# Receptance, query and gate for the own tokens only, and attention moved to earlier slots of a recurrence, in an eight-core kernel

## The chip, the cores and the metric

The kernel runs on all eight cores of one Trainium2 chip. The cores don't talk to each other: each computes the whole first block and the shared parts of the second, and finishes 32 of the 256 tokens. A time is the device time of the slowest core, in microseconds.

## What is computed

Two transformer blocks over 256 tokens of width 2048, in f32. The first block (`first_block`) is not touched. The second, cut to what matters here:

```python
def second_block(x, ...):
    h = rmsnorm(x, norm1_w[l])
    p = h @ w_in[l]
    z_rwkv, q, k, v = jnp.split(p, IN_SPLITS, axis=-1)
    y_rwkv = rwkv7_bidir(z_rwkv, mu_prev[l], mu_next[l], ...)
    y_attn = axial_gqa(q, k, v, q_norm_w[l], k_norm_w[l])
    x = x + jnp.concatenate([y_rwkv, y_attn], axis=-1) @ w_out[l]
    h2 = rmsnorm(x, norm2_w[l])
    x = x + peer_ffn(h2, w_pq[l], sub_keys[l], u_tab[l], v_tab[l])
    return rmsnorm(x, normf_w)
```

`rwkv7_bidir` mixes each column of its part of `p` with the token before and the token after (`z + mu_prev * (zp - z) + mu_next * (zn - z)`), and runs a linear recurrence over the tokens forwards and backwards. Receptance r reads the state, so it is needed only where an output is wanted. Its gate g comes from a sigmoid and a small product. `axial_gqa` is attention with 16 query heads and 4 key and value heads. So a core needs r, q and the gate for its 32 tokens (r and gate with a neighbour on either side, for the mixing), but keys, values, decays and rates for all tokens that its recurrence passes.

## The kernel before

**The projection `h @ w_in[l]`.** The weights are cut into 42 units of 128 output columns (`STAGES`, "w_in2"), each of two blocks of 1024 elements per partition (512 KB). SyncE loads block n into `wring`, a ring of four, once the low part of block n - 4 is made (L413). ACT writes its high bf16 part to `sring` (L438), VectorE the low part (L779); of 20 late blocks POOL makes two in three (`POOL_BLOCKS`, L723). TensorE adds up high x high, high x low and low x high (L1401 to L1403), 48 matmuls for a unit. `take_z` empties the bank (L1088 with mixing; L1086 for attention's units), ACT scales (L557) and VectorE adds the neighbours (`shift_z`, L963 and L966). TensorE has two banks, so it can be two units ahead of `take_z`.

Units 0 to 19 are the low-rank inputs, keys and values of the recurrence, 256 tokens wide. Units 20 to 27 are receptance, 32 to 39 queries, 40 and 41 the gate: 129 tokens wide (`z_span`), since every core's own tokens lie in its second half. 28 to 31 are attention's keys and values. VectorE's other work for the recurrence (decay sums, keys, rates) is tied to unit numbers in `take_z`; the lora products (L1513) and the products for the norm of the keys (L1523, L1531) run in `between(u)`.

**The recurrence** takes five slots of 64 tokens, in `ORDER` 0, 1, 3, 2, 4. Slots 2 and 4 (the fourth and fifth to run) hold own tokens. In each slot, triangles (L1618), products of pairs masked by VectorE (L1212, L1213), an inverse by five iterations (levels) of small f32 matmuls (L1659), with copies by ACT (L638, L641), subtractions by VectorE (L1218) and masks by POOL (L753), then the right side, u (L1727, copied in L1229), and the new state or the output. Units 30 to 41 run inside the slots, one in each level of the first two slots and in two of the third (`late_unit`). `attention(g, l)` puts a step of attention into level l of slot number g (from 0) on each engine: squares and means at (2, 2) to (2, 4), rope at (3, 0) and (3, 1), scores and exponentials at (3, 2) and (3, 3), transposes, bonus and mix at (4, 0) to (4, 3).

**The tail.** `w_tail` holds 32 tiles of 1 MB in seven places: 16 for the output projection (`out_tile`) and 16 for the queries of `peer_ffn` (`query_tile`), both at L1589, unsplit f32 with 32 stationary columns in four column groups. Tile p is asked for when tile p - 7 is used (L427); tile 6 waits for the third slot's state. Tiles 0 to 2 are used at (4, 4), 3 and 4 later in that slot, 5 to 7 between the steps of the group norm, 8 to 15 once the recurrence's output is there (L1273). Then come the norm of the own tokens, the query tiles, the choice of experts and the gathers of table rows.

Attention's output uses tiles 0 to 7, the recurrence's 8 to 15, in one PSUM bank; `residual` adds x to it (L1612).

The order on each engine is that of the code; engines wait for one another through semaphores.

## Time and profile before

| | us |
|---|---|
| three runs | 1745.97, 1746.25, 1748.25 |
| median | 1746.25 |
| profiled execution | 1750.12 |
| its span, slowest core (core 4) | 1748.3 |
| spans of the eight cores | 1731.7 to 1748.3 |
| TensorE busy | 1505.7 (86%) |
| VectorE busy | 970.4 (56%) |
| ACT busy | 706.9 (40%) |
| POOL busy | 218.6 (13%) |
| mean granted TensorE clock, core 4 | 0.907 of full speed |

All rows come from core 4 in the profiled execution; times within it count from the span's start. Shares of the whole span mix stages with different limits, so the stretch of the second block up to the gathers, 1048 to 1541.5, is read by itself.

### The profile page before, as it was taken

How to read it: one execution, taken by the hardware profiler on the slowest of the kernel's cores; microseconds unless marked ns; L12 is line 12 of the kernel's file. 1: busy time of each engine (PE TensorE's matmuls, PEld its weight loads, DVE VectorE, ACT ScalarE, POOL GpSimd, SP SyncE). 2: the span in 40 equal slices, each digit the busy share in tenths (PEclk: the TensorE clock that was granted, in tenths of full speed). 3: DMA queues.
4: the chain of work that ended last, by engine and by line, in shares of the span. 5: the costliest groups of instructions: out<-in, count | busy, mean ns of one | idle time of the engine just before them, and what ended most of it. 6: DMA issues, size and time to landing. Idle time of an engine off the chain costs nothing.

```text
span 1748.3 us, 35600 instructions; the slowest of 8 cores (1731.7 to 1748.3 us)
## 1 busy us (share of the span) xinstructions
PE 1505.7 (86%) x15706; PEld 1264.9 (72%) x15706; DVE 970.4 (56%) x1352; ACT 706.9 (40%) x998; POOL 218.6 (13%) x190
## 2 busy tenths in 40 slices
PE   7999999999999999999999998986898798633233
PEld 6888888888888888788888887876788684200000
DVE  5565786665565565454454546788655551243433
ACT  4444644455555555344444444655344251110000
POOL 0000001210000000000001000015533210043332
PEclk9999999999999999999999998997899898555555
DMA  7765545666666666566666667345333318979997
GB/s 216 250 195 175 175 156 188 199 199 203 202 201 202 202 202 203 174 201 201 201 204 199 201 201 247 111 164 175 126 114 117 129 27 276 346 255 338 340 338 288
DMA packets 85034, 355.74 MB, mean 203 GB/s; under 512 B 9232, under 2 KB 11664, under 8 KB 72336
## 3 DMA queue, kind: packets, MB, share of 16 engines
q1 hardware_dynamic: 71856, 277.42, 50.2%
q0 software_dynamic: 9216, 67.11, 11.1%
q10 hardware_dynamic: 3808, 8.93, 1.6%
q8 instruction: 124, 2.03, 0.5%
q14 instruction: 30, 0.25, 0.0%
HBM read 353.16 MB, written 0.26 MB: 202 GB/s over the span
## 4 chain that ended last, share of the span: by engine, by line
PE 71%; DMA 13%; DVE 9%; issue 3%; ACT 3%; POOL 0%; SPq 0%; ACTq 0%; POOLq 0%; DVEq 0%
PE ps L1401 20%; PE ps L1403 19%; PE ps L1402 19%; DMA arena<-in_u_tab,arena 5%; PE ps L1659 4%; DMA arena<-in_v_tab,arena 4%; DMA hbuf<-in_w_tail 2%; DVE sring L779 2%; DMA wring<-in_w_in 2%; DVE arena L1342 1%; ACT sring L438 1%; PE ps L1589 1%; PE ps L1399 1%; PE ps L1513 1%; DMA xT<-in_x 1%
## 5 line engine op out<-in xcount | busy, mean ns | idle before, releaser
L779 DVE TENSOR_TENSOR sring<-wring,sring 128x1024 bf16<-128x1024 f32 x440 | 539.1, 1232 | 494.9 <-ACT sring L438 494.1
L1401 PE MATMUL ps<-hbuf,sring 128*128 128x256 bf16 (+1 forms) x2352 | 622.1, 269 | 23.6 <-DVE aux L1088 20.8
L438 ACT ACTIVATE sring<-wring 128x1024 bf16<-128x1024 f32 x454 | 474.0, 1052 | 389.0 <-PE ps L1403 365.0
L1402 PE MATMUL ps<-hbuf,sring 128*128 128x256 bf16 (+1 forms) x2352 | 621.8, 269 | 0.0
L1403 PE MATMUL ps<-hbuf,sring 128*128 128x256 bf16 (+1 forms) x2352 | 621.7, 269 | 0.0
L1401 PE MATMUL ps<-arena,sring 128*128 128x256 bf16 x1280 | 349.7, 273 | 4.0 <-DVE arena L939 4.0
L1402 PE MATMUL ps<-arena,sring 128*128 128x256 bf16 x1280 | 349.7, 273 | 0.0
L1403 PE MATMUL ps<-arena,sring 128*128 128x256 bf16 x1280 | 349.6, 273 | 0.0
L1401 PEld LDWEIGHTS ps<-hbuf,sring 128*128 128x128 bf16 x2352 | 233.7, 99 | 57.3 <-DVE aux L1088 24.1
L1403 PEld LDWEIGHTS ps<-hbuf,sring 128*128 128x128 bf16 x2352 | 233.6, 99 | 24.0
L1402 PEld LDWEIGHTS ps<-hbuf,sring 128*128 128x128 bf16 x2352 | 233.6, 99 | 24.0
L1809 PE MATMUL ps<-arena 128*32 128x512 f32 x256 | 58.9, 1025 | 138.8 <-DVE arena L1346 100.6
L1809 PEld LDWEIGHTS ps<-arena 128*32 128x32 f32 x256 | 6.9, 141 | 191.5 <-DVE arena L1346 128.6
L1401 PEld LDWEIGHTS ps<-arena,sring 128*128 128x128 bf16 x1280 | 125.5, 98 | 19.0 <-DVE arena L939 4.3
L1403 PEld LDWEIGHTS ps<-arena,sring 128*128 128x128 bf16 x1280 | 125.6, 98 | 14.8
L1402 PEld LDWEIGHTS ps<-arena,sring 128*128 128x128 bf16 x1280 | 125.5, 98 | 14.7
L1342 DVE CUSTOM_DVE_ANT_0 arena<-arena 128x2048 f32<-128x2048 f32 x32 | 73.4, 2292 | 101.2 <-DMA arena<-in_u_tab,arena 100.7
L1659 PE MATMUL ps<-arena 64*64 64x64 f32 x2400 | 83.9, 228 | 19.8 <-DVE arena L1213 11.2
L1659 PEld LDWEIGHTS ps<-arena 64*64 64x64 f32 x2400 | 79.2, 143 | 27.4 <-issue 14.7
L687 ACT ACTIVATE arena<-arena 128x4 f32<-128x4 f32 x8 | 1.6, 205 | 178.2 <-DVE arena L1342 178.2
L714 POOL TENSOR_TENSOR aux<-xT 128x256 f32<-128x256 f32 x32 | 24.9, 777 | 379.3 <-DVE xT L809 379.3
L709 POOL MEMSET aux<- 128x256 f32 x2 | 0.6, 312 | 550.8 <-DVE aux L948 334.1
(364 smaller groups left out, 1227.2 us busy)
## 6 DMA issues: line engine op xcount, KB each, us to landing
wring<-in_w_in SPq DMA_DIRECT2D x172, 512.0 KB, 4.2
wring<-in_mlp_in SPq DMA_DIRECT2D x128, 512.0 KB, 4.1
wring<-in_mlp_out SPq DMA_DIRECT2D x128, 512.0 KB, 4.3
wring<-in_w_out SPq DMA_DIRECT2D x32, 512.0 KB, 4.2
wring<-in_w_tail SPq DMA_DIRECT2D x10, 1024.0 KB, 10.8
hbuf<-in_w_tail SPq DMA_DIRECT2D x10, 1024.0 KB, 15.2
sring<-in_w_tail SPq DMA_DIRECT2D x8, 1024.0 KB, 16.9
xT<-in_w_tail SPq DMA_DIRECT2D x4, 1024.0 KB, 13.6
```

The costliest lines, as they stand in the source:

```text
L438: S_.activation(sv[:, n % RING, 0], wv[:, n % RING], ACT.Copy).then_inc(hi_done, 1)
L714: G_.tensor_tensor(n_sq[:, r], x3[:, 2 * i + r], x3[:, 2 * i + r], ALU.mult).then_inc(sq_chunk, 1)
L779: V.tensor_tensor(sv[:, n % RING, 1], wv[:, n % RING], sv[:, n % RING, 0], ALU.subtract).then_inc(lo_done, 1)
L1342: V.tensor_tensor_reduce(out=junk, in0=rows[:, e % GATHERS], in1=hb, scale=1.0, scalar=0.0, op0=ALU.mult, op1=ALU.add, accum_out=dots[:, j ...
L1399: ins = mm(out, wv[:, b % RING, k], h32[:, kt], start=first, stop=last)
L1401: mm(out, sv[:, b % RING, 0, k], hi(kt)[:, at], start=first, stop=False)
L1402: mm(out, sv[:, b % RING, 0, k], lo(kt)[:, at], start=False, stop=False)
L1403: ins = mm(out, sv[:, b % RING, 1, k], hi(kt)[:, at], start=False, stop=last)
L1513: ins = mm(ps[:, 2 + i % 6, at:at + t1 - t0], lora[:, n, w, c * P:(c + 1) * P], pT2[:, unit, t0:t1], start=True, stop=True)
L1589: ins = mm(ps[TO * q:TO * q + TO, bank, 0:tile.shape[-1]], lhs, tile[:, q], start=first, stop=last)
L1659: ins = mm(out[b:b + HD, (c % 4) * HD:(c % 4 + 1) * HD], lhs[b:b + HD], rhs[b:b + HD], start=True, stop=True)
L1809: ins = mm(ps[TO * q:TO * q + TO, 0, :], gelu_spread[:, j], rows[:, e % GATHERS, 512 * q:512 * q + 512], start=j == 0, stop=j == SLOTS - 1)
```

## The change

- Of "w_in2", 24 full-width units are left: 0 to 19 and the four of attention's keys and values. None runs in the slots any more, and POOL splits nothing.
- Receptance, queries and gate come from `w_narrow`: 36 blocks of 512 KB, loaded by SyncE among the others into three places of their own and used unsplit. The own tokens' x, and the norm's factor for them, are picked and multiplied (`own_inputs`); TensorE takes them as stationary columns (32 for queries, 34 for receptance and gate) and the weights as moving ones. Two blocks follow each of the units 5 to 22. The products lie with tokens on partitions; ACT copies them out and TensorE turns them (after unit 14, and at the end).
- The lora's and key norm's banks shrink from six to four; some of VectorE's steps come one to six units earlier.
- The own decays are picked first, and the product with r follows in slot 0. Output, masks and bonus of the own slots cover 32 columns instead of 64.
- Attention's steps move from (2, 2) to (4, 3) into (0, 0) to (2, 3).
- Out tiles 0 to 7 run in levels 0 to 3 of the fourth slot, into bank 6 with the residual, which ACT copies out; VectorE adds it to the sum of the others.

```diff
-STAGES = [("w_in", 44, 2), ("w_out", 16, 2), ("mlp_in", 64, 2), ("mlp_out", 16, 8), ("w_in2", 42, 2)]
+STAGES = [("w_in", 44, 2), ("w_out", 16, 2), ("mlp_in", 64, 2), ("mlp_out", 16, 8), ("w_in2", 24, 2)]
...
-POOL_BLOCKS = [BLOCK0["w_in2"] + 40 + k for k in range(20) if k % 3 < 2]
...
+NARROW = 36
+NARROW_HELD = 3
+NARROW_FROM = 5
...
+            def load_narrow(i):
+                if i == 0:
+                    sp.wait_ge(blk_mm, BLOCK0["w_in2"])
+                if i >= NARROW_HELD:
+                    sp.wait_ge(nar_mm, i - NARROW_HELD + 1)
+                sp.dma_start(narrow_ring[i % NARROW_HELD], A["w_narrow"][i]).then_inc(nar_in[i % NARROW_HELD], 16)
...
                     sp.dma_start(wring[:, n % RING * BLK:(n % RING + 1) * BLK], A[name][k]).then_inc(w_arrived[n % RING], 16)
+                    if name == "w_in2" and k % 2:
+                        for i in (k - 16, k - 15):
+                            if i >= 0:
+                                load_narrow(i)
+            for i in range(UNITS["w_in2"] * 2 - 15, NARROW):
+                load_narrow(i)
...
+                if u == 13:
+                    act.wait_ge(nar_mm, 16)
+                    act.wait_ge(acc_done, 2 * KD)
+                    act.wait_ge(xo_ready, 1)
+                    S_.activation(q_tok, ps[:, 6, :], ACT.Copy).then_inc(nar_act, 1)
...
+                if (g, l) == (3, 4):
+                    act.wait_ge(tile_mm, HALF)
+                    S_.activation(x_att, ps[:, 6, :], ACT.Copy).then_inc(xa_copied, 1)
...
+            def own_inputs():
+                link(pick(xw[:, :, 0:TO + 1], own_windows(x3), own))
+                pick(xw[:, :, TO + 1:TO + 2], own_ends(x3), own).then_inc(xo_ready, 1)
+                v.wait_ge(xo_ready, 1)
+                n_y3, nw3 = n_y.unsqueeze(1), nw.unsqueeze(1)
+                link(pick(nw3[:, :, 0:TO + 1], own_windows(n_y3), own))
+                link(pick(nw3[:, :, TO + 1:TO + 2], own_ends(n_y3), own))
+                link(V.tensor_tensor(ho, xw, par[:, PCOL["norm1"]:PCOL["norm1"] + KD].unsqueeze(2).to_broadcast([P, KD, TO + 2]), ALU.mult))
+                V.tensor_tensor(ho, ho, nw3.to_broadcast([P, KD, TO + 2]), ALU.mult).then_inc(ho_ready, 1)
...
+            def shift_own():
+                v.wait_ge(nar_act, NAR_ACT["window1"])
+                V.tensor_tensor(zt_own, zw[:, :, 0:TO], own_window(PCOL["mu_prev"] + SHIFTED, PCOL["mu_prev"] + SHIFTED + 10), ALU.mult)
...
+                V.tensor_tensor(r_all, r_all, zt_own, ALU.add).then_inc(aq_own, 1)
+                v.wait_ge(aq_own, 1)
+
+            def decayed_r():
+                for n in OWN_SLOTS:
+                    V.tensor_tensor(AQ[:, :, n, 1, 0:TO], AQ[:, :, n, 1, 0:TO], r_all[:, 0:8], ALU.mult).then_inc(aq_own, 1)
...
+                    v.wait_ge(e_ready, 3)
+                    for n in OWN_SLOTS:
+                        ins = pick(AQ[:, :, n, 1, 0:TO], halves(EE[:, :, n * CK:(n + 1) * CK]), half)
+                    ins.then_inc(prep_done, 1)
...
-            pick(yr, halves(YS), half).then_inc(y_dve, 1)
...
+            V.tensor_tensor(xtok, ps[:, 3, :], x_att, ALU.add).then_inc(own_dve, 1)
...
+                lora_sums(ZL.get(u, ()))
+                if NARROW_FROM <= u < NARROW_FROM + NARROW // 2:
+                    narrow(2 * (u - NARROW_FROM))
+                    narrow(2 * (u - NARROW_FROM) + 1)
...
+            def narrow(i):
+                pe.wait_ge(nar_in[i % NARROW_HELD], 16 * (i // NARROW_HELD + 1))
+                block = narrow_ring[i % NARROW_HELD]
+                if i == 0:
+                    pe.wait_ge(ho_ready, 1)
+                if i < 16:
+                    for h in range(2):
+                        at = TO * (2 * h + i % 2)
+                        ins = mm(ps[at:at + TO, 6, :], ho[:, i, 1:TO + 1], block[:, 512 * h:512 * h + 512], start=i < 2, stop=i >= 14)
+                elif i < 32:
+                    for h in range(2):
+                        ins = mm(ps[64 * h:64 * h + 34, 7, :], ho[:, i - 16], block[:, 512 * h:512 * h + 512], start=i == 16, stop=i == 31)
...
+            from_h("w_in2", 2, after=between)
+            turn_own()
...
+                if g == 3 and l < 4:
+                    if l == 0:
+                        pe.wait_ge(yo_ready, 1)
+                        pe.wait_ge(att_dve, AFTER_DVE["bonus_scaled"])
+                        pe.wait_ge(vt_copied, 2 * g + 2)
+                    out_tile(2 * l)
+                    if l == 3:
+                        residual()
+                    out_tile(2 * l + 1)
...
-            pe.wait_ge(prep_done, 2)
-            pe.wait_ge(q_done, 2)
+            pe.wait_ge(prep_done, 3)
+            pe.wait_ge(nar_act, NAR_ACT["window1"])
...
+                if g == 3:
+                    pe.wait_ge(xa_copied, 1)
```

## Rows read from the trace of the kernel before

**Rows 1.** Stretches of core 4: us, busy time by engine, clock, DMA share, GB/s
```profile
1048.00:1177.10 129.10, 118.68 (x1012) 104.26 (x1010) 94.90 (x141) 74.75 (x123) 3.90 (x1) 0.96 0.54 177
1177.10:1243.30 66.20, 46.29 (x497) 41.25 (x497) 59.19 (x61) 31.63 (x37) 35.72 (x16) 0.82 0.52 168
1243.30:1291.30 48.00, 44.57 (x907) 41.30 (x908) 22.89 (x35) 20.07 (x37) 14.89 (x11) 0.96 0.36 123
1334.30:1380.60 46.30, 38.51 (x801) 35.34 (x797) 22.36 (x39) 15.21 (x34) 13.65 (x8) 0.85 0.37 124
1380.60:1418.40 37.80, 30.69 (x687) 27.65 (x689) 22.39 (x40) 15.31 (x37) 9.46 (x6) 0.91 0.20 58
1418.40:1456.80 38.40, 36.45 (x905) 30.60 (x903) 14.72 (x30) 13.65 (x32) 7.90 (x6) 1.00 0.22 67
1456.80:1541.50 84.70, 56.48 (x458) 23.49 (x458) 17.52 (x57) 8.99 (x14) 5.81 (x6) 0.61 0.98 333
```
The engines of this view are PE, PEld, DVE, ACT and POOL, in that order.

**Rows 2.** Two short stretches, TensorE only: us, busy (instructions), clock, DMA
```profile
1122.60:1133.10 10.50, 10.50 (x97) 1.00 0.31 101
1319.70:1322.60 2.90, 2.90 (x49) 1.00 0.14 49
```

**Rows 3.** TensorE in order of time, fifth slot, last iteration and first tiles
```profile
1442.79 3.02 PE L1659 MATMUL ps<-arena 64*64 64x64 f32 x96
1445.74 1.92 PE L1589 MATMUL ps<-wring,arena 128*32 128x512 f32 x16
```

**Rows 4.** Costliest groups of the page: busy us, mean ns of one, idle before
```profile
L779 DVE TENSOR_TENSOR sring<-wring,sring 128x1024 bf16<-128x1024 f32 x440 | 539.1, 1232 | 494.9 <-ACT sring L438 494.1
L1401 PE MATMUL ps<-hbuf,sring 128*128 128x256 bf16 (+1 forms) x2352 | 622.1, 269 | 23.6 <-DVE aux L1088 20.8
L438 ACT ACTIVATE sring<-wring 128x1024 bf16<-128x1024 f32 x454 | 474.0, 1052 | 389.0 <-PE ps L1403 365.0
```

**Rows 5.** VectorE in order of time, the same operation before and beside POOL
```profile
1171.55 0.47 DVE L963 SCALAR_TENSOR_TENSOR arena<-aux,par,arena 128x255 f32<-128x255 f32 x1
1176.26 2.01 DVE L963 SCALAR_TENSOR_TENSOR arena<-aux,par,arena 128x255 f32<-128x255 f32 x1
```

**Rows 6.** Waits from 1048 to 1246: us in total, times, longest
```profile
PE ps L1401 <- DVE aux L1088: 20.8, 11, 3.5
```

**Rows 7.** TensorE, one batch of the lora; and the spreading of key norms
```profile
1106.82 2.42 PE L1513 MATMUL ps<-arena 128*128 128x192 f32 x18
L1531 PE MATMUL ps<-arena,aux 32*128 32x256 f32 x16 | 3.8, 649 | 3.5 <-DVE arena L1047 3.5
```

**Rows 8.** The line that loads 512 KB blocks, L413
```profile
DMA to landing us min/median/max: 3.3/4.2/13.1
```

**Rows 9.** VectorE in order of time: first subtraction of each slot, last iteration, copy of u
```profile
1252.66 0.42 DVE L1218 TENSOR_TENSOR arena<-arena,ps 128x256 f32<-128x256 f32 x1 [1.74 <-PE ps L1659]
...
1300.89 0.42 DVE L1218 TENSOR_TENSOR arena<-arena,ps 128x256 f32<-128x256 f32 x1 [1.09 <-PE ps L1659]
...
1347.19 0.42 DVE L1218 TENSOR_TENSOR arena<-arena,ps 128x256 f32<-128x256 f32 x1 [1.99 <-PE ps L1659]
...
1394.70 0.42 DVE L1218 TENSOR_TENSOR arena<-arena,ps 128x256 f32<-128x256 f32 x1 [1.18 <-PE ps L1659]
...
1413.27 0.89 DVE L1218 TENSOR_TENSOR arena<-arena,ps 128x256 f32<-128x256 f32 x2 [1.09 <-PE ps L1659]
...
1428.30 0.42 DVE L1218 TENSOR_TENSOR arena<-arena,ps 128x256 f32<-128x256 f32 x1 [0.35 <-PE ps L1659]
...
1453.78 0.68 DVE L1229 COPY arena<-ps 64x512 f32<-64x512 f32 x1 [7.51 <-PE ps L1727]
```

**Rows 10.** Tail: output of the recurrence, SyncE's first later tile, last query tile
```profile
1469.60 0.42 DVE L1273 TENSOR_TENSOR arena<-arena,ps 128x256 f32<-128x256 f32 x1 [2.65 <-PE ps L1758]
...
1471.42 0.33 SPq L427 DMA_DIRECT2D xT<-in_w_tail  x1
...
1535.65 1.93 PE L1589 MATMUL ps<-hbuf,arena 128*32 128x256 f32 x16 [0.89 <-DMA hbuf<-in_w_tail]
```

More of the change, by code:

```diff
@@ L356, in lo_part @@
         def lo_part(n):
[L357 to L359 removed]
+            return lo_done, n - RAW + 1
         def tile_in(p):
@@ L1155, in attention @@
             def attention(g, l):
-                if (g, l) == (2, 2):
-                    pick(qa, quarters(pT2[:, Q0:Q0 + 8]), own).then_inc(own_in, 1)
-                if (g, l) == (2, 3):
+                if (g, l) == (0, 0):
+                    shift_own()
+                if (g, l) == (0, 2):
+                    decayed_r()
+                if (g, l) == (0, 1):
                     v.wait_ge(att_pe, AFTER_PE["squares"])
@@ L1535, in _ @@
-            from_h("w_in2", 2, tokens_of, between, units=range(LATE))
+                lora_sums(ZL.get(u, ()))
+                if NARROW_FROM <= u < NARROW_FROM + NARROW // 2:
+                    narrow(2 * (u - NARROW_FROM))
+                    narrow(2 * (u - NARROW_FROM) + 1)
+                if u == 14:
+                    pe.wait_ge(nar_act, NAR_ACT["q_copied"])
+                    pe.wait_ge(zl_used, 16)
+                    pe.wait_ge(const_in, 32)
+                    for h in range(2):
+                        for c in range(4):
+                            ins = mm(ps[:, 4 + h, c * TO:(c + 1) * TO], q_tok[64 * h:64 * h + 64, c * P:(c + 1) * P], own_token[64 * h:64 * h + 64], start=True, stop=True)
+                    ins.then_inc(own_turned, 1)
@@ new lines, in turn_own @@
+            def turn_own():
+                pe.wait_ge(nar_act, NAR_ACT["g1_copied"])
+                pe.wait_ge(bc_used, 10)
+                for h in range(2):
+                    rows = slice(64 * h, 64 * h + 34)
+                    for c in range(4):
+                        mm(ps[:, 4 + h, c * 34:(c + 1) * 34], r_tok[rows, c * P:(c + 1) * P], ident[rows, rows], start=True, stop=True)
+                    ins = mm(ps[:, 4 + h, 136:170], g_tok[rows], ident[rows, rows], start=True, stop=True)
+                ins.then_inc(own_turned, 1)
@@ L1676, in _ @@
                         by_head(ps[:, c // 4], TR[:, (l + 1) % LEVELS_HELD, c], Mc[:, c], c, x_ready)
-                    u = late_unit(g, l)
-                    if u:
-                        if l == 0:
-                            pe.wait_ge(vt_copied, 2 * g + 2)
-                        product("w_in2", lambda kt: h_hi[:, kt], lambda kt: h_lo[:, kt], span=tokens_of, units=[u], bank=6, base=T)
                     attention(g, l)
```

385 lines of the change are left out of this document (186 added, 199 removed).

## The prediction

> **What bounds the kernel now.** I first cut the second block into stretches [rows 1]: the projection stream from 1048 to 1243.3, five slots of the recurrence up to 1456.8, and the tail, in which weights and then table rows are loaded. The reader should see three different limits. Up to 1177.1 TensorE is busy for 118.7 of 129.1 us; this part is nearly TensorE's own. From 1177.1 to 1243.3 it is busy for only 46.3 of 66.2 us at a granted clock of 0.82, while VectorE is busy for 59.2: VectorE sets the pace. In the slots TensorE is busy for nine tenths again and DMA for a third or less. From 1456.8 on the DMA share is 0.98.
>
> Next come the prices. A projection matmul of 256 columns has a pitch of 0.109 us (96 in 10.5 us), so a unit of 48 costs 5.23 us; with 129 columns 48 take 2.9 us [rows 2]. An iteration over the inverse costs TensorE 3.02 us when nothing waits (48 matmuls, two records each), and the tile product behind it starts with no gap; two tiles of four 32-column matmuls take 1.92 us, 0.9 or a little less each [rows 3]. So four f32 matmuls on different column groups run together: 512 columns cost 0.87 us, not four times that. A block of weights is split in 1.05 us on ACT and 1.23 on VectorE [rows 4].
>
> Of VectorE's slow stretch a part is contention: the same shift operation takes 0.47 us before and 2.01 us at 1176.26 [rows 5], where POOL, with 35.7 us of work in that stretch [rows 1], begins to split weights. In the whole stream TensorE waited 20.8 us for L1088, which empties its banks [rows 6].
>
> **The change, part by part.** The sum is made against one profiled execution, with a span of 1748.3 us and 1750.1 us around it; the median of the three runs is 1746.25. I take the difference from the trace and subtract it from the median.
>
> *The stream.* 18 units of 129 columns go (8 in the stream, 10 in the slots), with 36 splits on ACT and on VectorE or POOL. 24 full units stay, two of which (L1086's value units) come out of the slots. 36 narrow blocks enter, unsplit. Queries: 32 stationary columns in four groups; two blocks should share 0.87 us, I take 0.95 per unit, eight units, 7.6. Receptance: 34 columns take two groups each, so both matmuls of one block run together and the next block waits: 1.75 per unit, eight units, 14. Gate: 2 units at 1.75. The nearest row is the tile product [rows 3]; from below the narrow work costs 18 x 0.95 = 17, from above, if nothing overlapped, 50. Turning takes 8 and 10 small matmuls; nine of the lora's took 2.42 us [rows 7], 0.27 each: 2.1 and 2.7.
>
> Unit 19 ended at 1177.1. By then the new stream has 7.6 + 2.1 + 7 x 1.75 = 22 us more on TensorE; own_inputs makes VectorE 3.2 us later at unit 2 (eight more small picks and two products of 544 elements against the old pick of 2.8 us), too early for slack. Against this about 5 us of the waits for L1088 lie under narrow work, as the units grow by a quarter or more while VectorE's part stays: 1197. Then four full units (20.9), the spreading of the key norms (3.8, L1531 [rows 7]) and three pairs of narrow blocks (5.2): 1227. Of 84 blocks to split 48 are left; at 1.2 they are 58 us, and with some 75 of other work VectorE stays below TensorE. POOL's splits are gone, and the 2.0 us operations with them.
>
> *What is late next.* The narrow blocks go through SP's queue, between the big ones. The second block of a pair is issued only when the second split of the unit before is done (2.4 us behind that unit's end, ACT 1.05 and VectorE 1.2), behind a big block (0.5 us with issue); it must be there two units later, less one unit of work: end of unit v + 2.9 + landing + 0.87 + 5.23 gives the end of unit v + 2. Blocks of 512 KB landed in 3.3 to 13.1 us, median 4.2 [rows 8]. With 4.2 the two units take 13.2, and TensorE's own 2 x 7.0 hides it; behind another block in a stream of 300 GB/s I take 5.8, which makes 7.4 per unit instead of 7.0 (6.2 for queries). That is 0.4 to 1.2 us for 13 units, 7 in all, from 0 to 17 x 4. I put 4 to it, since the lora units (3.2 us more each) are not touched. A wait of SP for nar_mm is met before the split that the next big block needs, so the big blocks aren't held.
>
> After the last unit VectorE has B_ (2.8) and four picks of decays (2.4) before TensorE may start the triangles: 5.9 us instead of 1.9 (L1618's wait for POOL); the turning and ACT's copies lie beside it. 1227.2 + 4 + 5.9 = 1237.1, against 1243.3: **-6**.
>
> *The slots.* I cut each at its first subtraction L1218 and at the copy L1229 [rows 9]. The slots begin at 1243.3, 1291.3, 1334.3, 1380.6 and 1418.4. From there to L1218: 9.35, 9.6, 12.9, 14.1, 9.9. A bare slot from there to L1229: four iterations of 3.02 and 5.1 for the last (1413.27 to 1418.4), 17.2. No split and no unit remains in any, so what is left is bare plus attention. Slot 3 before had rope, scores, exponentials: 23.7, so that work costs 6.5. Slot 4 had transposes and the mix, 25.5, less four tiles 3.8, so 4.5. Slot 2 had squares and means: 33.4 - 17.2 - 7.7 for two units (2.9 each [rows 2] and 0.95 until ACT and VectorE are back), 8.5; in slot 0 the pick is gone from this chain and shift_own (five operations of 320 elements, 2.3 us) comes, mostly under the iteration: 7, between 5 and 9. New slot 0: 9.4 + 17.2 + 7 = 33.6. Slot 1: 9.6 + 23.7 = 33.3. Slot 2: 12.9 + 21.7 = 34.6. Slot 3: 14.1, less 0.6 as the masks of own columns halve, 17.2, eight tiles 7.0, residual 1.1, and 1.5 for ACT's copy of bank 6, which waits for the last tile and which TensorE waits for before it takes the bank back: 40.3. Slot 4: 9.4 + 17.2 + 2.9 to its end: 29.5. Sum 171.3 against 213.5: **-42**. The cover of the unit matmuls is gone; POOL's masks (1.25 us each) become the next in line, and end 2 us or more ahead.
>
> *The tail.* y is added without a pick, and the residual is gone from here: -1.2 after slot 4. The rest is a transfer count. L1273 ended at 1470.0; then tiles 13 to 31 were still to be asked for, the first at 1471.4, and the last was used at 1535.65: 19 tiles at 3.38 us [rows 10]. With eight tiles used in slot 3, tiles up to 14 wait in place; 17 are left, the first asked for 1.9 us after L1273: 59.3 instead of 65.6, **-6**. The earlier transfers run beside slots 3 and 4, whose DMA share is 0.20 to 0.22 [rows 1]; tile 7, wanted at the fourth iteration, is asked for 10 us ahead.
>
> Sum: -6 - 42 - 1 - 6 = -55; 1746 - 55 = **1691**.
>
> **A rule against this change.** The tile product follows the 64-wide matmuls without a gap [rows 3], so I put nothing on changing the array's shape. The Trainium skill, "TensorEngine Tiling (Array Packing)", Key Properties, says that switching the tiling mode drains TensorE. By that, 18 units would pay two drains each. What a drain can cost I take from a row: a projection matmul lasts 0.269 us from start to end against its pitch of 0.109 [rows 4], so 0.16 us, x36 = 5.8 us: 1697 by the rule, 1691 by the row.
>
> **The rivals.**
> - *Landings set the stream.* If they take 8 us beside 300 GB/s, a unit takes 8.5: 1.1 for 13 units, 14 us more, 1705. For it: the highest landing in [rows 8], and tiles of twice the size landing in the tail only when DMA is full. Against: at the projection's rate it was 4.2.
> - *Slower than before: SP's queue.* With a landing of 13.1, the maximum seen, the loop above gives 11.0 per unit, 68 us over 17 units: less the 4 already counted: 1691 + 64 = 1755. It decides from a landing of about 12.5 us on, where 17 units cost the 55 us. Against: that maximum is one block beside the 3 MB lora load.
> - *No overlap in narrow products*, because each f32 matmul of 34 columns runs alone: 7 + 14 + 3.5 = 24 us more, 1715.
> - *Attention is exposed*: four slots lose 3 us more each, as VectorE and ACT are in order and a wait there holds the next subtraction: 1703.
> - *Drains* at each change of shape, as in the paragraph above, or a tail that gains nothing: 1697.
> - *TensorE fills all of its waits* and stays at full clock where it was 0.82, 16 us less: 1675.
>
> **How the numbers follow.** My forecast has 0.35, the rivals 0.2, 0.04, 0.08, 0.15, 0.08 and 0.1. From 1670 to 1715 all but the slow queue and the ends of some cases are in. A difference of 0.2%, 3.5 us, is about what can be told from none: faster 0.95, same 0.01, slower 0.04.
>
> **What would show it.** Right: 24 units with a period near 7.4 us; slot 0 beginning about 1237 and the slots taking 171 us; four iterations in slot 1 near 3 us where nothing waits; the stretch from L1273 to the last query tile about 59 us. Wrong: TensorE waiting for in_w_narrow by 10 us or more; narrow matmuls at twice 0.87; a slot above 40 us other than slot 3; a wait for in_w_tail inside slot 3. The forecast falls if the slots save less than 30 us or the stream ends after 1243.

## The result and the profile after

The changed kernel takes 1726.13 us (median) against 1746.11 for the kernel before on the same chip: 0.9881 of its time, 95% interval 0.9862 to 0.9901. It is faster, by 20 us instead of the 55 forecast, and 1726 lies outside the range of 1670 to 1715. The profiled execution took 1725.17 us with a span of 1723.3; its slowest core is core 0, which the rows below show.

First the stretches of core 0, cut at the same events as before: the stream, slots 0 to 4, and the part of the tail that loads weights. Columns as in [rows 1].

```profile
core 0: us, PE busy (x) PEld busy (x) DVE busy (x) ACT busy (x) POOL busy (x), PEclk, DMA share, GB/s
1046.00:1250.60 204.60, 182.51 (x1461) 136.09 (x1459) 129.92 (x195) 94.11 (x147) 0.00 (x0) 0.94 0.68 229
1250.60:1289.30 38.70, 30.97 (x669) 28.96 (x671) 21.38 (x30) 13.24 (x30) 15.38 (x11) 0.82 0.28 98
1289.30:1321.40 32.10, 28.75 (x717) 26.20 (x713) 17.19 (x29) 14.32 (x36) 13.12 (x8) 1.00 0.01 3
1321.40:1357.00 35.60, 31.19 (x758) 29.35 (x756) 16.00 (x27) 13.05 (x31) 13.66 (x8) 0.90 0.01 3
1357.00:1406.00 49.00, 37.84 (x778) 29.74 (x775) 15.62 (x27) 14.66 (x32) 9.46 (x6) 0.90 0.67 214
1406.00:1437.40 31.40, 27.85 (x781) 26.24 (x777) 10.99 (x23) 11.88 (x28) 7.91 (x6) 1.00 0.03 7
1448.60:1520.00 71.40, 42.15 (x370) 14.01 (x370) 15.81 (x64) 8.04 (x15) 5.80 (x6) 0.64 0.94 314
```

Forecast were a first slot at 1237.1 and slots of 33.6, 33.3, 34.6, 40.3 and 29.5. The slots that transfer next to nothing, 1 and 2, came out at 32.1 and 35.6. Three stretches did not: the stream ended at 1250.6, later even than before (1243.3); slot 0 took 38.7; and slot 3, the one slot with a DMA share of 0.67, took 49.0.

What TensorE waited for in the stream (line, its releaser: us in total, times, longest):

```profile
PE ps L1590 <- DMA arena<-in_w_narrow: 10.3, 4, 3.1
PE ps L1437 <- DVE aux L1138: 7.4, 3, 3.5
PE ps L1593 <- DMA arena<-in_w_narrow: 1.5, 2, 1.0
```

L1138 takes a unit out of its bank, as L1088 did; its waits fell from 20.8 [rows 6] to 7.4. In their place stand 11.8 us for narrow blocks (L1590 queries, L1593 receptance). The loads of these blocks (L411):

```profile
L411 SPq DMA_DIRECT2D arena<-in_w_narrow x36: 328/430/1633, 1076.5 to 1232.3; - x36
...
DMA to landing us min/median/max: 3.3/6.3/10.2
```

The median landing, 6.3 us, is near the 5.8 assumed. The reader should look at the first issue: 1076.5, while the unit ahead of its use ended at 1083.5.

```profile
1076.47 0.44 SPq L411 DMA_DIRECT2D arena<-in_w_narrow  x1
```

This block landed 10.2 us later, at 1086.6, and TensorE began with it at 1086.7; the second, issued at 1080.9, also took 10.2. With the assumed 5.8 us the first would have been there at 1082.3, in time, and the second at 1086.7, some 2.6 us late. So two things meet here: the blocks are asked for late, and these first ones land slowly.

The waits of slot 3, 1357 to 1406:

```profile
PE ps L1746 <- DVE arena L1254: 4.3, 2, 4.0
PE ps L1746 <- issue: 3.2, 1, 3.2
PE ps L1674 <- issue: 2.5, 1, 2.5
PE ps L1799 <- issue: 1.0, 1, 1.0
```

The 4.0 us of the first row is the wait for VectorE's masks on the products of pairs (3.8 in the same slot before). "issue" means that the engine stood idle though the profile shows nothing that it waited for. A further 1.5 us of the kind stand at 1406.5, in slot 4. The 2.5 us stand ahead of tile 7, but that tile had landed at 1380.6, 11 us earlier, so it is no wait for a tile.

### The profile page after: what moved, and what is told of

The parts are those of the page before. It is cut to its first block, busy times and chain, and to the rows that moved or that the text cites. A ratio compares the mean times of both kernels' runs of the same rounds, so it can differ in the third digit from the quotient of the medians.

```text
span 1723.3 us, 34166 instructions; the slowest of 8 cores (1708.3 to 1723.3 us)
## 1 busy us (share of the span) xinstructions
PE 1481.5 (86%) x15070; PEld 1219.6 (71%) x15070; DVE 919.5 (53%) x1303; ACT 675.6 (39%) x965; POOL 178.3 (10%) x174
## 4 chain that ended last, share of the span: by engine, by line
PE 75%; DMA 14%; DVE 6%; issue 2%; ACT 1%; another core or an unknown queue 1%; SPq 0%; POOL 0%; ACTq 0%; POOLq 0%; DVEq 0%
PE ps L1437 20%; PE ps L1439 20%; PE ps L1438 20%; DMA arena<-in_u_tab,arena 5%; PE ps L1746 4%; DMA arena<-in_v_tab,arena 4%; DMA sring<-in_w_tail 2%; DMA arena<-in_w_narrow 2%; DVE arena L1378 1%; PE ps L1674 1%; PE ps L1435 1%; PE ps L1886 1%; DMA wring<-in_w_in 1%; DVE sring L803 1%
## 5 line engine op out<-in xcount | busy, mean ns | idle before, releaser
L803 DVE TENSOR_TENSOR sring<-wring,sring 128x1024 bf16<-128x1024 f32 x418 | 511.6, 1227 | 494.7 <-ACT sring L451 494.2
L451 ACT ACTIVATE sring<-wring 128x1024 bf16<-128x1024 f32 x418 | 438.9, 1053 | 422.3 <-PE ps L1439 402.4
L1437 PE MATMUL ps<-hbuf,sring 128*128 128x256 bf16 x2064 | 566.5, 274 | 7.4 <-DVE aux L1138 7.4
L1438 PE MATMUL ps<-hbuf,sring 128*128 128x256 bf16 x2064 | 566.1, 274 | 0.0
L1439 PE MATMUL ps<-hbuf,sring 128*128 128x256 bf16 x2064 | 565.9, 274 | 0.0
L1437 PEld LDWEIGHTS ps<-hbuf,sring 128*128 128x128 bf16 x2064 | 203.2, 98 | 51.9 <-issue 18.2
L1439 PEld LDWEIGHTS ps<-hbuf,sring 128*128 128x128 bf16 x2064 | 203.2, 98 | 24.7
L1438 PEld LDWEIGHTS ps<-hbuf,sring 128*128 128x128 bf16 x2064 | 203.2, 98 | 24.4
L1438 PEld LDWEIGHTS ps<-arena,sring 128*128 128x128 bf16 x1280 | 125.6, 98 | 14.7
L545 ACT ACTIVATE aux<-aux 128x256 f32<-128x256 f32 x64 | 26.7, 417 | 103.4 <-DVE aux L972 103.4
```

The source lines that it names most:

```text
L451: S_.activation(sv[:, n % RING, 0], wv[:, n % RING], ACT.Copy).then_inc(hi_done, 1)
L545: S_.activation(sqr[:, r], rl[:, r], ACT.Square)
L803: V.tensor_tensor(sv[:, n % RING, 1], wv[:, n % RING], sv[:, n % RING, 0], ALU.subtract).then_inc(lo_done, 1)
L1437: mm(out, sv[:, b % RING, 0, k], hi(kt)[:, at], start=first, stop=False)
L1438: mm(out, sv[:, b % RING, 0, k], lo(kt)[:, at], start=False, stop=False)
L1439: ins = mm(out, sv[:, b % RING, 1, k], hi(kt)[:, at], start=False, stop=last)
```

## The experiments

Each kernel is the changed kernel with the edit shown. The kernel before took 1746.1 to 1752.2 us on the chips used, so kernels are compared by their ratio to the kernel before on their own chip. Cores differ too, so the stages are medians of the eight cores in the profiled execution, in us: the stream from VectorE's first take to the first triangle, the slots, slot 4 up to the copy of u, from there to the product that ends y, and the tail to the end.

| kernel | stream | slot 0 | 1 | 2 | 3 | 4 | y | tail | ratio (95%) |
|---|---|---|---|---|---|---|---|---|---|
| before | 187.3 | 46.4 | 43.0 | 43.7 | 38.4 | 35.7 | 13.0 | 277.3 | 1 |
| changed | 195.9 | 38.0 | 32.7 | 35.8 | 48.9 | 27.5 | 14.5 | 270.0 | 0.9881 (0.9862 to 0.9901) |
| e1 narrow early | 189.3 | 37.7 | 33.3 | 35.9 | 49.2 | 27.5 | 14.5 | 272.1 | 0.9837 (0.9820 to 0.9853) |
| e2 window late | 197.9 | 31.6 | 32.7 | 35.7 | 48.7 | 27.5 | 14.5 | 270.9 | 0.9842 (0.9827 to 0.9857) |
| e3 tiles held | 195.4 | 38.5 | 32.7 | 35.5 | 41.4 | 35.2 | 14.4 | 271.3 | 0.9891 (0.9874 to 0.9909) |
| e4 not reloaded | 178.8 | 37.6 | 33.3 | 35.9 | 49.9 | 27.6 | 14.4 | 272.2 | 0.9776 (0.9760 to 0.9793) |
| e5 tiles paced | 197.8 | 37.7 | 33.3 | 35.9 | 42.5 | 31.1 | 14.5 | 273.6 | 0.9871 (0.9853 to 0.9889) |
| e6 narrow ordered | 184.3 | 37.6 | 33.4 | 35.7 | 48.8 | 27.9 | 14.5 | 275.1 | 0.9799 (0.9786 to 0.9813) |
| e7 window spread | 194.1 | 38.3 | 32.1 | 35.6 | 49.1 | 27.7 | 14.5 | 272.9 | 0.9858 (0.9843 to 0.9873) |
| e8 together | 182.3 | 32.2 | 32.1 | 35.6 | 43.1 | 30.7 | 14.1 | 274.2 | 0.9737 (0.9724 to 0.9751) |
| e9 tiles twice | 197.7 | 37.6 | 37.6 | 35.5 | 48.0 | 27.7 | 14.5 | 273.1 | 0.9917 (0.9889 to 0.9944) |
| e10 not paced | 182.1 | 32.0 | 33.4 | 36.1 | 49.0 | 27.8 | 14.5 | 274.0 | 0.9748 (0.9726 to 0.9771) |
| e11 output back | 199.4 | 37.6 | 33.3 | 35.9 | 34.2 | 31.7 | 13.9 | 278.6 | 0.9860 (0.9827 to 0.9893) |
| e12 all, output back | 181.4 | 32.0 | 33.3 | 36.1 | 34.5 | 31.1 | 14.7 | 279.8 | 0.9726 (0.9700 to 0.9752) |

How far to trust a column: where a stage was not edited, the stream came out between 195.4 and 199.4, and the tail with the output half in slot 3 between 270.0 and 275.1.

**e1, the first narrow blocks.**

```diff
+                    if name == "w_in2" and k in (9, 10, 11):
+                        load_narrow(k - 9)
                     if name == "w_in2" and k % 2:
                         for i in (k - 16, k - 15):
-                            if i >= 0:
+                            if i >= NARROW_HELD:
                                 load_narrow(i)
```

> Edit: the loads of the first three narrow blocks are issued beside w_in2's wide blocks 9, 10 and 11 instead of 15, 17 and 17; the later ones stay. Theory (the first narrow loads are asked for too late): TensorE's waits of 3.13 and 2.68 us for them go, and with them most of the half clock behind them; the first triangle is at 1243 to 1245 instead of 1250.6, and the time 1719. Rival (the narrow loads as such are too slow for the stream, three places are too few): the same time is waited at the blocks behind, the first triangle stays within 1.5 us of 1250.6 and the time within 2 us of 1726.

On core 0 the first narrow products began 0.07 us before unit 5's end, with no wait, and the first triangle came at 1240.9; over the cores the stream is 6.6 us shorter, the ratio 0.0044 lower, 7.7 us. On all eight cores unit 6 now ends 6.3 us after unit 5, where it was 12.2 to 17.2. The theory holds. The landings themselves were no shorter: these three blocks took 13.8, 12.1 and 12.1 us beside the wide ones, but were issued 27 us and more before their use. So slow landings cost nothing once the request is early. What stays on core 0 (lines here are two higher than in the changed kernel):

```profile
PE ps L1439 <- DVE aux L1140: 6.8, 3, 3.5
PE ps L1592 <- DMA arena<-in_w_narrow: 4.8, 2, 4.1
PE ps L1595 <- DMA arena<-in_w_narrow: 1.7, 2, 0.9
```

The 4.1 us follow from SyncE's order: it issued nothing from 1131.7 to 1140.4, standing at a wide block whose place VectorE freed late, and only then asked for the narrow block, whose place was free from 1135 on.

**e6, the order of the later ones.** On top of e1:

```diff
-                    if name == "w_in2" and k % 2:
-                        for i in (k - 16, k - 15):
+                    if name == "w_in2" and k % 2 == 0:
+                        for i in (k - 15, k - 14):
```

> Edit: the early loads of the first three narrow blocks, and each later pair one place earlier in SyncE's order, behind the even wide block instead of the odd one. Theory (the later waits come from SyncE's order: it stands at a wide block whose place VectorE frees late while a narrow place is free): the waits for later narrow blocks, 6.6 us in the run with early loads alone, fall below 2 us; the stream, 189.3 us there as a median of the cores, takes 184 to 186, and the time is 1716 to 1718. Rival (the landings themselves are too long for three places): the waits stay at 5 us or more and the stream at 188 to 190. Third possibility: the wide blocks come late instead, and the stream takes over 191.

The stream fell by 5.0 more, to 184.3, as the theory said, and the ratio by 0.0038. But its waits did not fall below 2 us: core 0 still shows this, most of it one wait of 3.3.

```profile
PE ps L1592 <- DMA arena<-in_w_narrow: 4.3, 2, 3.3
```

The order mattered; it was not the whole of it.

**e4, no narrow block loaded again.** I wrote in the expectation that the first three blocks are as late as in the changed kernel. That was a mistake: this kernel also has the early loads of e1, so it is read against e1.

```diff
             def load_narrow(i):
+                if i >= NARROW_HELD:
+                    return
...
-                pe.wait_ge(nar_in[i % NARROW_HELD], 16 * (i // NARROW_HELD + 1))
+                pe.wait_ge(nar_in[i % NARROW_HELD], 16)
```

> Only the first three narrow blocks are loaded and every later product reads one of these three places, so 33 loads of 512 KB are left out and queries, receptance and gate are other numbers. The first three are as late as before. Theory (the stream lost to landings of narrow blocks, first and later ones): of the waits the 6.0 us of the later ones go and the 5.8 of the first stay, and the first triangle is at 1243 to 1246. Rival (TensorE's own work and VectorE's set the stream, and the waits only took its place): the first triangle stays at 1249 or later. If it falls to 1240 or below, the traffic of 16.9 MB beside the wide blocks cost more than the waits show.

Against e1 the stream loses another 10.5 us, to 178.8; on core 0, 9.6. There the pairs that had waited, with the unit behind the longest wait (matmul pitch 0.139 instead of 0.109), are 11.4 us shorter from start to start; 6.5 of these are the waits shown above. New waits of other kinds, 1.8 us, stand against it, so nothing is left over for the traffic that is gone. The rival, that TensorE's own work sets the stream, is refuted: late narrow blocks cost it 17.1 us in all, and without them it is 5.6 us shorter than forecast (178.8 against the 184.4 from the first take, 1052.7 before, to 1237.1).

**e7, own_inputs in three parts.**

```diff
                 if u == 2:
-                    own_inputs()
+                    own_x()
+                if u == 3:
+                    own_norm()
+                if u == 4:
+                    own_h()
```

> Edit: VectorE's own_inputs in three parts, the pick of x at unit 2, that of the norm at unit 3, the two products at unit 4, instead of all at unit 2. Theory (its 7.2 us in one piece make the take of unit 3 late, 3.5 us of wait and half clock behind it): units 4 to 6 begin 2 to 4 us earlier; but the first narrow blocks are still asked for late, so about half shows in the stream, which takes 193 to 194 instead of 195.9. Rival (VectorE's sum before unit 6 counts, not where it is): unit 6 begins as before, within 1 us.

The piece as it stood (VectorE, 1066.6 to 1073.8, in the changed kernel; columns: busy us, mean ns, idle before):

```profile
L995 DVE SCALAR_TENSOR_TENSOR arena<-xT,tail_cst,arena 128x528 f32<-128x528 f32 (+1 forms) x5 | 2.8, 561 | 0.2
...
L995 DVE SCALAR_TENSOR_TENSOR aux<-aux,tail_cst 128x33 f32<-128x33 f32 (+1 forms) x5 | 1.2, 241 | 0.2
L993 DVE TENSOR_SCALAR arena<-xT,tail_cst 128x528 f32<-128x528 f32 (+1 forms) x2 | 0.7, 367 | 0.0
L1015 DVE TENSOR_TENSOR arena<-arena,aux 128x544 f32<-128x544 f32 x1 | 0.7, 725 | 0.0
L1014 DVE TENSOR_TENSOR arena<-arena,par 128x544 f32<-128x544 f32 x1 | 0.7, 724 | 0.0
```

It is 7.2 us in one piece. In the changed kernel TensorE waited 2.6 us ahead of unit 4 and 3.5 ahead of unit 5, and both units ran at a pitch of 0.145 (7.1 us instead of 5.4). TensorE in units 4 and 5, changed kernel and then e7 (us, busy, clock, DMA share, GB/s):

```profile
1065.86:1072.94 7.08, 7.08 (x48) 0.76 0.35 138
1076.46:1083.54 7.08, 7.08 (x48) 0.76 0.79 241
...
1063.51:1068.92 5.41, 5.41 (x48) 1.00 0.51 182
1070.69:1076.10 5.41, 5.41 (x48) 1.00 0.91 300
```

A granted clock of 0.76 means that part of the unit ran at the lower of the two levels, 1.2 GHz, and the rest at 2.4. Only the second wait comes from own_inputs: the first had ended at 1065.9, before own_inputs began, and the kernel before has it too (2.5 us on core 4, the same pitch behind it). Spread, both waits were 1.8, both units ran at 0.109, and unit 6 began 41.4 us after unit 1 instead of 47.0. Over the eight cores TensorE waited 3.5 to 5.2 us ahead of unit 5 in the changed kernel and at most 1.8 in e7, and that unit ended 30.4 us after the first take (median), 25.6 in e7 and 25.8 in the kernel before. So the effect at its place is almost 5 us, larger than expected, and the rival (VectorE's sum counts, not its place) falls. In the time it does not show by itself (0.9858 and 0.9881 have overlapping intervals): the first narrow blocks are still late, and the stream's 194.1 is within its scatter.

**e2, the token shift out of slot 0's first iteration.**

```diff
-                if (g, l) == (0, 0):
+                if (g, l) == (0, 4):
                     shift_own()
-                if (g, l) == (0, 2):
+                if (g, l) == (1, 3):
                     decayed_r()
```

> Edit: the token shift of the own windows (shift_own) runs on VectorE in slot 0's fifth iteration instead of its first, the two products of decayed_r in slot 1's fourth instead of slot 0's third. Theory (the shift took 8.2 us instead of 2.3 because it ran beside GpSimd's large products of that moment): it takes 2 to 3.5 us in the new place, slot 0 falls from 38.7 to 32 to 34 us, slot 1 grows by less than 1.5, and the time is 1720 to 1722. Rival (8.2 us is what these five instructions cost anywhere): they take 8 us again, slot 0 stays at 37 to 39, and the time within 2 us of 1726.

In the changed kernel, from 1259 to 1268.4:

```profile
L1025 DVE TENSOR_TENSOR aux<-arena,c 128x320 f32<-128x320 f32 x1 | 2.6, 2640 | 0.0
L1024 DVE TENSOR_TENSOR aux<-arena,par 128x320 f32<-128x320 f32 x1 | 2.2, 2160 | 0.0
L1026 DVE TENSOR_TENSOR aux<-aux 128x320 f32<-128x320 f32 x1 | 1.4, 1433 | 0.0
L1027 DVE TENSOR_TENSOR aux<-arena,par 128x320 f32<-128x320 f32 x1 | 1.4, 1433 | 0.0
L1259 DVE TENSOR_TENSOR arena<-arena,ps 128x256 f32<-128x256 f32 x3 | 1.3, 421 | 1.2 <-PE ps L1746 1.1
L1028 DVE TENSOR_TENSOR aux<-aux 128x320 f32<-128x320 f32 x1 | 0.5, 491 | 0.0
```

and on GpSimd in the same stretch:

```profile
L777 POOL TENSOR_TENSOR arena<-arena,xT 128x512 f32<-128x512 f32 x2 | 2.9, 1448 | 0.1
...
L772 POOL TENSOR_TENSOR xT<-xT 128x1024 f32<-128x1024 f32 x1 | 2.5, 2481 | 0.1
...
L770 POOL TENSOR_TENSOR xT<-arena,cst 128x1024 f32<-128x1024 f32 x1 | 1.9, 1911 | 0.1
```

The five operations of the window in the experiment, at 1284:

```profile
L1026 DVE TENSOR_TENSOR aux<-aux 128x320 f32<-128x320 f32 x1 | 0.5, 493 | 0.0
L1027 DVE TENSOR_TENSOR aux<-arena,par 128x320 f32<-128x320 f32 x1 | 0.5, 493 | 0.0
L1028 DVE TENSOR_TENSOR aux<-aux 128x320 f32<-128x320 f32 x1 | 0.5, 492 | 0.0
L1024 DVE TENSOR_TENSOR aux<-arena,par 128x320 f32<-128x320 f32 x1 | 0.5, 484 | 0.0
L1025 DVE TENSOR_TENSOR aux<-arena,c 128x320 f32<-128x320 f32 x1 | 0.5, 481 | 0.0
```

The same instructions take 2.4 us instead of 8.2; slot 0 falls by 6.4 (the two products of decayed_r left it too), slot 1 doesn't grow, and the ratio falls by 0.0039, 6.8 us. Within the changed kernel the fifth of them, L1028, began at 1267.7, when GpSimd had ended its last product (1267.3), and took 0.49 us. The subtraction L1259, which has one operand in PSUM, kept its 0.42 us beside GpSimd's products in slot 1 (1298.9 to 1304.3). The Trainium skill, "GPSIMD Engine Reference", section 1 (Specifications), says that GpSimd shares its SBUF interfaces with VectorE and contends with instructions that read two SBUF inputs; by that rule the five would suffer and the subtraction would not, and the trace agrees.

**e3, the tiles behind the eighth held back** until slot 3's output is copied (p counts from 0, so tile 8 is the first held).

```diff
                 else:
                     sp.wait_ge(tile_mm, p - TILES_HELD + 1)
+                    if p == 8:
+                        sp.wait_ge(y_dve, 1)
```

> Edit: SyncE holds the loads of the tail's tiles from the eighth on until slot 3's output is copied. Those tiles are then late in the tail, so the time grows, to 1730 to 1740, and the verdict rests on slot 3's span. Theory (TensorE's stalls without a wait in slot 3, 2.5, 3.2 and 1.5 us, come from the tiles' transfers beside it, which delay the fetch of its instructions): slot 3 falls from 49.0 to 42 to 44 us, and a like stall may come where the transfers go now. Rival (they belong to the work itself: out_proj's eighth tile arrives late, the copy of the attention's part): slot 3 stays at 47 to 50 us.

Waits of TensorE in slot 3 (lines two higher):

```profile
PE ps L1748 <- DVE arena L1256: 4.4, 2, 4.1
PE ps L1801 <- issue: 1.0, 1, 1.0
```

and in slot 4, where the transfers are now:

```profile
PE ps L1748 <- issue: 4.7, 2, 3.3
PE ps L1748 <- DVE arena L1256: 0.8, 1, 0.8
```

Slot 3 fell by 7.5 to 41.4, a little below the range and 1.1 above the forecast of 40.3; slot 4 rose by 7.7. The stalls follow the transfers. The remaining 1.0 us is the wait for ACT's copy of bank 6, put at 1.5 in the forecast. The time did not grow as much as I expected (0.9891): the tail hardly noticed.

**e9, transfers where there were none.**

```diff
                 elif p < TILES_HELD:
+                    sp.wait_ge(bd_done, 1)
+                    for again in range(6):
+                        sp.wait_ge(slot_in[again], 16 * (1 + (again < 4)))
+                        sp.dma_start(tiles[again], A["w_tail"][again]).then_inc(slot_in[again], 16)
...
-            return slot_in[k], 16 * (times + (k < 4))
+            return slot_in[k], 16 * (times + (k < 4) + (k < 6))
```

> Edit: at the beginning of slot 1, where the core otherwise transfers nearly nothing, SyncE loads the six tiles that already lie in their places once more (6 MB, the same values); no instruction of TensorE, VectorE or ScalarE changes or waits for them. Theory (transfers of tiles beside a slot stall TensorE's instructions, wherever that slot's work comes from): slots 1 and 2 together take 72 to 76 us instead of 68.5, with gaps of 1 to 4 us on TensorE that name no wait; the time 1730 to 1733. Rival (the stalls come from slot 3's own work, the output tiles between its levels): slots 1 and 2 stay within 1 us of 68.5 and the time within 2 us of 1726.

Slot 1 rose from 32.7 to 37.6 us and slots 1 and 2 together to 73.1, as the theory said. The ratio is 0.0036 higher, about 6 us, but its interval overlaps the changed kernel's, so the slots carry the verdict. Nobody waits for these loads, and slot 1 has no tile products; its rows on core 0 (lines four higher) have a new first one:

```profile
PE ps L1750 <- issue: 3.3, 1, 3.3
PE ps L1803 <- issue: 1.2, 1, 1.2
PE ps L1750 <- DVE arena L1258: 1.1, 1, 1.1
```

In the changed kernel the same slot had

```profile
PE ps L1799 <- issue: 1.6, 1, 1.6
PE ps L1746 <- DVE arena L1254: 1.1, 1, 1.1
PE ps L1636 <- DVE arena L1221: 0.3, 1, 0.3
```

That tile transfers cause the stalls is thereby shown. The gap is not their whole price. Slot 1 on core 0, in the changed kernel and in e9 (columns as in [rows 1]):

```profile
1289.00:1321.10 32.10, 28.75 (x716) 26.20 (x714) 17.19 (x29) 14.32 (x36) 13.12 (x8) 1.00 0.01 3
1289.70:1327.90 38.20, 32.04 (x718) 28.12 (x714) 17.26 (x29) 14.29 (x36) 13.10 (x8) 0.91 0.47 167
```

Of the 6.1 us more, 3.3 are the gap; the granted clock is 0.91 instead of 1.00, and part of the time at the lower level stands right behind the gap (0.57 from 1312.6 to 1316.0).

What the transfers delay is told by the packets that carry instructions. The page of the profile counts a queue of its own for them (packets, MB, share of 16 engines):

```profile
q8 instruction: 119, 1.95, 0.5%
```

These packets are of 16 KB. Set against TensorE's gaps named "issue" beside tile transfers (start and end in us, core 0; before: core 4):

```
kernel     gap of TensorE             instruction packet     resumed after its end by
before     1364.30 to 1367.26 (2.96)  1364.53 to 1366.12     1.14
changed    1389.02 to 1391.54 (2.52)  1388.95 to 1390.24     1.30
changed    1396.58 to 1399.74 (3.16)  1397.37 to 1398.59     1.15
changed    1406.50 to 1408.01 (1.51)  1405.47 to 1406.68     1.33
e3         1421.97 to 1425.27 (3.30)  1422.94 to 1423.88     1.39
e9         1309.31 to 1312.61 (3.30)  1310.30 to 1311.27     1.34
```

Each time TensorE resumes 1.14 to 1.39 us after such a packet ends; two shorter gaps (e3, 1416.32 to 1417.75, and before, 1406.66 to 1407.79) end 1.46 and 1.42 us after one. Over all eight cores of the changed kernel, slots 3 and 4 have 17 such gaps of 1.4 us and more, and they end 1.15 to 1.54 us after a packet. Two kinds of "issue" are something else. The gaps of 1.0 to 1.6 us at L1799 (L1803 in e9) stand in slots without transfers too and end 2.7 us and more after a packet. And the longest of the changed kernel, 4.06 us in slot 0 (1264.66 to 1268.72), ends 6.4 us after one, but 0.1 us after the subtraction that stood behind shift_own; it is gone in e2. In slot 3 of e3, with the same instructions and few transfers, the packets begin 3.7 to 6.6 us apart after the first pair; in slot 3 of the changed kernel 7.3 to 8.6. So the instructions come late. The trace doesn't name the engine that a packet is for, nor does it show the queueing: that these are TensorE's, and that they stand behind tile packets in their DMA engine, is the likely reading, not a measured one. The stream has the same DMA share, 0.68, and no such gap. Its matmuls follow one another at 0.109 us where those of a level have 0.033, and its packets begin 15 to 16 us apart (1191.4, 1206.6, 1223.0, 1238.5).

**e5, one tile in flight.**

```diff
                     sp.wait_ge(tile_mm, p - TILES_HELD + 1)
+                    if p < 2 * TILES_HELD:
+                        sp.wait_ge(*tile_in(p - 1))
```

> Edit: of the tail's tiles, each from the eighth to the fourteenth is asked for only when the one before it has landed, so that one of 1 MB at a time is in flight beside slot 3. Theory (TensorE's instructions are fetched late because the fetch stands behind several tiles' packets; depth is what counts): its stalls in slot 3 shrink to under 2 us in sum and slot 3 takes 42 to 44 us instead of 48.9, slot 4 grows by no more than 1; time 1720 to 1722. Rival (any transfer beside it delays the fetch, the number of bytes counts, not the depth): slots 3 and 4 together stay at 76 us (48.9 and 27.5 now), the time within 2 us of 1726.

Between the two theories: slot 3 fell by 6.4, slot 4 rose by 3.6, so 2.8 us of the stalls went; the tail was 3.6 longer, and the ratio, 0.9871, can't be told from 0.9881. In the nine kernels that have the output half in slot 3 and no pacing, slots 3 and 4 together take 75.7 to 77.5, so the 73.6 here is clear of scatter: depth counts for some, the bytes for more.

**e8 and e10, the edits together,** with pacing and without.

> All four edits together: narrow blocks early and a place forward, own_inputs in three parts, the token shift in slot 0's fifth iteration, tiles one at a time. If the terms are separate and each theory holds: stream 182 (against 195.9), slot 0 31.6 (38.0), slot 3 43 (48.9), so 26 us less than the changed kernel on every core, 1700. If pacing and order bring nothing (the rivals of their runs): stream 187, slot 3 49, time 1711. Waits that only move to the tail would show in it as more than 272 us.

> The run with all four edits, without the pacing of the tiles. If pacing only moves the stalls: stream 182, slot 0 32, slot 3 49, slot 4 27.5, and the ratio to the kernel before within 0.001 of 0.9737. If pacing was worth the 2.8 us that slots 3 and 4 showed: 0.9753. If it cost the tail more than it gave: 0.972 or less.

e8 is 0.0144 below the changed kernel, 25 us of the 26 that the sum of the single terms gave. So the first requests, the order and the token shift are separate terms; what own_inputs adds to them is not shown in the time (stream 182.3 here and 184.3 in e6, a difference within its scatter). e10's 0.9748 can't be told from e8's 0.9737: pacing isn't worth anything that the time shows.

**e11, the output half back in its old place.**

```diff
-                if g == 3 and l < 4:
...
-                    out_tile(2 * l)
-                    if l == 3:
-                        residual()
-                    out_tile(2 * l + 1)
+                if (g, l) == (4, 4):
+                    pe.wait_ge(yo_ready, 1)
+                    for p in range(3):
+                        out_tile(p)
...
-                if g == 3:
-                    pe.wait_ge(xa_copied, 1)
...
+                if g == 4:
+                    out_tile(3)
...
+                if g == 4:
+                    out_tile(4)
...
+            residual()
             pe.wait_ge(y_dve, 2)
...
+            out_tile(5)
...
+            out_tile(6)
+            out_tile(7)
             pe.wait_ge(yo_rwkv, 1)
```

> One part of the change undone: the attention half of the output product leaves slot 3 and stands where it stood before, three tiles in slot 4's last iteration, two beside its copies, three between the sums of y's norm; it accumulates in one bank, so the copy of the attention's part is gone. Forecast by the prediction's own terms: slot 3 gives 9.6 back, slot 4 takes 4, the tail 6 to 7: 0 to 2 us slower than the changed kernel, 0.9881 to 0.9893. Theory after the result (slot 3 pays 17 us for it, 7.5 of them stalls beside the tiles' transfers): slot 3 falls from 48.9 to 31 to 33, slot 4 with its tiles takes 33 to 37, the tail 276 to 278: 1 to 5 us faster than the changed kernel, 0.985 to 0.9875. If the move of the transfers into slot 4 brings all the stalls with it, the two come out even.

Slot 3 gives 14.7 us back, slot 4 takes 4.2 and the tail 8.6; slots 3 and 4, y and the tail together are 358.4 instead of 360.9. The ratio, 0.9860, is lower by 0.0021, but the intervals overlap; its unedited stream, 199.4, is the longest measured. In slot 3 the output half earned nothing that can be told from zero; the forecast's own terms gave it 0 to 2 us.

**e12, e11 with the edits of e10.**

> Narrow blocks early and a place forward, own_inputs in three parts, the token shift in the fifth iteration, and the output half back in its old place, no pacing. If the terms add: stream 182, slot 0 32, slots 1 and 2 68, slot 3 32, slot 4 35, to y 14, tail 277; 22 us off the changed kernel for stream and slot 0 and 1 to 5 for the output, so a ratio of 0.971 to 0.975. If the tail gives back what the stream gains, 0.976 or more.

0.9726 of the time before, which is some 1698 us on the chip of the first runs, 28 less than the changed kernel: the terms add. It is the lowest ratio measured; from e8 and e10 its interval does not separate it.

## Why the prediction was wrong

It was right about the direction, about slots 1 and 2 (32.1 and 35.6 for 33.3 and 34.6), about slot 4 (27.5 to the copy of u on the median core, forecast 26.6), about what the narrow products cost (start to start a pair of query blocks took 0.99 us, forecast 0.95; receptance 1.85 for 1.75) and nearly about the tail (medians -7.3, core 0 -4, forecast -6; from L1308, which was L1273, to the last query tile 58.3 us, forecast 59.3). It missed 35 us. Of these, 5 are the base: the profiled execution of before lay 4 us above its median, that of the changed kernel 1 below. The spans missed by 30 (1748.3 - 55 against 1723.3): the stream 13.5, slot 0 5.1, slot 3 8.7, slot 4 1.9, the tail 1 to 2. These steps failed:

- *"It must be there two units later"*, the period of narrow loads. That sum took the loop as running and never asked when it starts. The loads are tied to wide blocks 15 and 17 in SyncE's order, so the first block was asked for 7 us before its use, and it and the next took 10.2 us to land, not 5.8; from unit 5's end to unit 6's end 16.9 us went by instead of 6.2. e1 gets 6.6 of it back on the median core. For the later ones I put 4 us; on core 0 they cost 11.7 from start to start, 6.0 of it waits and the rest the slower products and units behind them. Part of this is the assumption "a wait of SP for nar_mm is met before the split": it is the split that is late, and the narrow loads stand behind it (e6: -5.0). Late narrow blocks cost 17.1 us in all (e4). The rival "landings set the stream" (14 us more) named the right resource, but not the cause: the median landing was 6.3, not 8, and the longest ones, 12 to 14 us, cost nothing in e1, where they were asked for early.
- *"own_inputs makes VectorE 3.2 us later"*: unit 5 ended 4.9 us later than before (1083.5 for 1078.6), 1.7 more than I put in. The operations took 7.2 us for the 6.0 implied, and the wait that they caused left one unit partly at the lower clock, 1.7 us more, which the sum hadn't counted (e7).
- Against these stands a gain that I undervalued. The stream came 13.5 us late. The terms above make it 10.7 (16.9 for 6.2), 7.7 (11.7 for 4) and 1.7 later, and VectorE's work after the last unit was 1.0 shorter than put in, so between units 6 and 19 some 10.6 us went where I had put 5. The fall of L1088's waits from 20.8 to 7.4 is not this gain: 12.7 of the 20.8 lay behind unit 19, where the forecast counted TensorE's work alone. Which of the waits and slow units of before make it up was not tested.
- *"shift_own ... mostly under the iteration"*, 2.3 us: it took 8.2 beside GpSimd's state products, and slot 0 came out 5.1 above forecast. e2 gives 6.4 back. [rows 5] had shown VectorE's operation at four times its length beside GpSimd; I took that contention as gone with GpSimd's splits and didn't ask what else GpSimd does at that moment.
- *"The earlier transfers run beside slots 3 and 4, whose DMA share is 0.20 to 0.22"*, priced at nothing. They cost 7.5 us of slot 3 (e3, e9) and 1.5 us at the start of slot 4. The trace of before had such a gap, 2.96 us named "issue" in its slot 2 while four tiles were on their way (issued from 1357.5, landed by 1373.4), and I did not look for it. Without the transfers slot 3 takes 41.4 for 40.3.

The rule on drains: from a projection matmul to a narrow one, or back, the next begins 0.07 us before the end of the one ahead; among projection matmuls 0.16. That is 0.09 us a change, 3.3 for 36. The Trainium skill, "TensorEngine Tiling (Array Packing)", Key Properties, says that changing the tiling mode drains TensorE; the trace shows something like it at a little over half of the 5.8 us that I worked out, too little to decide anything.

Attention exposed was put at 12 us over four slots; slots 1 and 2 show -1.2 and +1.0, so it didn't happen. TensorE filling its waits happened in part: the stream's granted clock was 0.94, after 0.96 and 0.82 before [rows 1].

Open: why the unedited tail scattered between 270 and 275 us (after e6, whose stream is 11.6 us shorter, it was 5.1 longer); how the instruction packets are held up; and whether a fourth place for narrow blocks would end e6's last waits, which wasn't tried.

## What to carry to other kernels

When a loop of loads is added to a queue, work out when its first item is issued and what it stands behind, not only its period. When work is moved on VectorE, list what GpSimd does at the new time; operations with two SBUF operands took up to 5.5 times as long there (2.64 us for 0.48). And "idle" DMA beside a stage of many short instructions isn't free: here seven megabytes of tiles cost 7.5 us in slot 3 and 7.7 in slot 4 when they were held until then, and six cost 4.9 in slot 1.

## What the runs showed of the hardware

Instructions come in 16 KB packets through DMA, and TensorE can run out of them, as far as the times of packets and gaps tell: gaps of 1.5 to 3.3 us on the cores shown, named "issue", when 1 MB tiles are transferred beside matmuls of 0.033 us, and none beside matmuls of 0.109 at the same DMA share. Two loads of ScalarE's queue (the gate's weights, issued at 1376.7 and 1377.1) took 29.3 and 31.1 us to land beside those tiles, and 4.9 and 6.5 us in e3, without them. A wait of 2.1 to 4.1 us on TensorE cost more than itself: the unit behind it ran at a pitch of 0.124 to 0.152 us instead of 0.109, 0.7 to 2.0 us more, at a granted clock of 0.76 where it was read (units 4 and 5).
